# Order of the numerator copy and the scaled state on ScalarE in an mLSTM scan, and the number of its PSUM banks

## Chip, cores and metric

One Trainium2 chip, all 8 of its cores, one program on each. Each core computes one prompt sequence (2048 tokens) and sixteen short sample sequences (8 tokens each); nothing is exchanged between cores. The metric is the device time of the slowest core in microseconds, the median of several executions. Lower is better.

## What is computed

One layer of a hybrid decoder trunk. Two groups of heads read the same normalised input and one projection joins them:

```
xn = rmsnorm(x, g_norm);  proj = xn @ w_in      # xm, zm, om, fh, qh, ih, zh
xc = silu(causal_conv(xm));  q, k from xc, v from xm, per head
# mLSTM, 4 heads, chunk by chunk (state C: 128 x 256, n: 128)
s   = (q k^T) * D
num = s @ v + g * (q @ C);   den = sum(s) + g * (q @ n)
h   = num / max(|den|, exp(-m))
C   = decay * C + (w * k)^T v;   n = decay * n + sum(w * k)
hm  = (layernorm(h) * sigmoid(om) + m_skip * xc) * silu(zm)
# HGRN2, 8 heads: another chunkwise recurrence, gives oh
y = rmsnorm(x + concat(hm, oh) @ w_out, g_final)
```

The outputs are y for prompt and samples and the new states of both recurrences.

## The kernel before

The program is written by hand in five instruction streams (TensorE "PE", VectorE "DVE", ScalarE "ACT", GpSimd "POOL", SyncE "SP"). Each engine works through its stream in order; semaphores are the only ties. The class `Sig` counts a semaphore up in one stream (`up`) and lets another wait for that count (`at`). The class `Ring` hands out PSUM banks in turn: whoever takes a bank waits for the reader of its last contents.

The tokens go in two passes: p = 0 takes tokens 0 to 1023 of the prompt, p = 1 tokens 1024 to 2047 and the 128 sample tokens. A pass has the stages norm, hgrn, mlstm and fin, and every stage ends in a barrier of all five engines (`stage_end`, L296 to L299). The change lies in the stage mlstm alone.

In that stage the mLSTM scan runs over 4 heads of 8 tiles of 128 tokens: a step A is head h = A // 8 and tile i = A % 8, and each engine's stream is written as one loop over A (PE L574, ACT L920, DVE L1442, POOL L1925), with the work of earlier and later steps mixed in at fixed places.

PE, step A, in order: the scores k q^T of the tile (`m_scores`, L509, bank 3); values and keys of the next head's tile A-1 (`tok`, L487 and L491); at some tiles q and k of the next head (`qk`, L477); a group or two of eight matmuls for the output gates z and o (`zo`, `dense`, L605); after a unit is done, transposes of its normalised rows (`m_tr`, L534); in pass 1 two sample sequences (`s_inter`, L551, L554); and last the step's own products (`m_out`): the numerator, masked scores times values (L517) plus q times the scaled state Cd (L520), in the bank of ring N, and the state product (L524) in bank 6. A unit is 4 tiles in pass 0 and 3 in pass 1 (`units`). The tokens, q, k, z, o and the sample products share banks 0 to 2 (ring D), so each of them waits for an eviction on ACT or DVE of three takes before.

ACT, step A: `m_state` (L895) makes Cd of step A from the state CF; `num_copy` (L906) copies the numerator of step A-1 from PSUM to `numh`; then `tok` (L869) evicts the next head's values, `qk` (L851) its q, and `zo` (L881, L883) the gates. In pass 0 the first tile of a head has no Cd.

DVE, step A: in pass 1 the sample states of step A-1 (`s_update`, L1426); the state update CF of step A-1 (`m_update`, L1334); the mask of step A's scores (`m_mask`, L1325); the statistics of the numerator of step A-1 (`stats`, L1350, L1352), which wait for its copy; the scaled keys ktil of the next head (`tok`, L1316); k (`qk`, L1299); and after a unit's last tile, by `post_steps`, the divisors (L1366 to L1374) one step later and the gating (L1387, L1392, some 2.7 us in pass 0) four steps later. POOL takes the roots, the normalised rows (`hidden`, L1883), the skip (L1859) and the last product (L1892) of each unit.

So the recurrence runs from the state product on PE (L524) over CF on DVE to Cd on ACT and the next numerator on PE. Ring N holds one bank, number 4. Bank 5 (ring S) takes the samples' numerators in pass 1 and is free in the scan of pass 0.

Of the kernel before, what the change touches and what calls it, by code (L numbers as in the profile page):

```python
# [60 lines left out]
def build_program(table):  # L61
# [42 lines left out]
    with ExitStack() as st:  # L104
# [3 lines left out]
        def sig(name, step=1):  # L108
            return Sig(nc, st, name, table, step)
# [167 lines left out]
        p_out, a_out, v_out = (sig(n) for n in ("p_out", "a_out", "v_out"))  # L277
# [12 lines left out]
        def tiles(p):  # L290
            return 8 if p == 0 else 9
# [14 lines left out]
        def units(p):  # L306
            return [(0, 512, 0, 4), (512, 512, 4, 8)] if p == 0 else [(0, 384, 0, 3), (384, 384, 3, 6), (768, 384, 6, 9)]

        def unit_of(p, i):
            return i // 4 if p == 0 else i // 3  # L310
# [37 lines left out]
        def zo_groups(p, A):  # L348

            nu = len(units(p))  # L350
            every = [(k, c, w) for k in range(1, 4 * nu) for c in range(2) for w in "zo"]
            per = 2 if p == 0 else 3
            return every[A * per // 2:(A + 1) * per // 2] if p == 1 else every[A:A + 1]
# [33 lines left out]
        def num_slot(p, k, j):  # L387
            return (k % 2) * 4 + j if p == 0 else (k % 3) * 3 + j
# [6 lines left out]
        def tensor_program(e):  # L395
# [115 lines left out]
            def m_out(p, h, i):  # L511
                cs = slice(i * 128, (i + 1) * 128)
                first = p == 0 and i == 0
                b = hbank(ringN, ("n", p, h, i), a_out, p, h, i)
                e.wait_ge(*v_scan.at(p, h, i, "sT"))
                e.wait_ge(*a_proj.at(p, h, "v", i))
                m = e.matmul(banks[b][:, 0:257], lhsT=sTsb[i % 2][:], rhs=v1[:, i, 0:257], start=True, stop=first)  # L517
                if not first:
                    e.wait_ge(*a_scan.at(p, h, i))
                    m = e.matmul(banks[b][:, 0:257], lhsT=qT[:, cs], rhs=Cd[i % 2][:, 0:257], start=False, stop=True)  # L520
                m.then_inc(*p_scan.up(p, h, i, "n"))
                b = hbank(ringC, ("c", p, h, i), v_scan, p, h, i, "CF")
                e.wait_ge(*v_proj.at(p, h, "k", i))
                e.matmul(banks[b][:, 0:257], lhsT=ktil[:, i, :], rhs=v1[:, i, 0:257], start=True, stop=True).then_inc(*p_scan.up(p, h, i, "c"))  # L524
# [85 lines left out]
            def hbank(which, key, reader, *more):  # L610
                b, free = which.take(key, (reader,) + more)
                if free is not None:
                    e.wait_ge(*free[0].at(*free[1:]))
                return b
# [182 lines left out]
        def scalar_program(e):  # L797
# [23 lines left out]
            def gate_in(p):  # L821
                for u, (c0, n, _, _) in enumerate(units(p)):
                    b = ringG.of("gif", p, u)
                    e.wait_ge(*p_gate.at(p, "IF", u))
                    e.activation(out=IG[:, c0:c0 + n], in_=banks[b][0:4, 0:n], func=AF.Identity, bias=bg[:, 0:1]
                                 ).then_inc(*a_gate.up(p, "IG", u))
                    e.activation(out=SPt[:, c0:c0 + n], in_=banks[b][32:36, 0:n], func=AF.Exp, scale=-1.0, bias=bgf[32:36, 1:2]
                                 ).then_inc(*a_gate.up(p, "SP", u))
                W = tiles(p) * 128
                e.wait_ge(*a_gate.at(p, "SP", len(units(p)) - 1))  # L830
                e.activation(out=SPt[:, 0:W], in_=SPt[:, 0:W], func=AF.Ln, bias=one4[0:4, 0:1]).then_inc(*a_gate.up(p, "ln"))
# [12 lines left out]
            def qk(p, h, u):  # L844
                c0, n, t0, t1 = units(p)[u]
                b = ringD.of("q", p, h, u)
                n = min(n, 1024 - c0)
                e.wait_ge(*p_proj.at(p, h, "qT", u))
                if h > 0:
                    e.wait_ge(*p_scan.at(p, h - 1, min(t1, 8) - 1, "n"))  # L850
                m = e.activation(out=qT[:, c0:c0 + n], in_=banks[b][:, 0:n], func=AF.Copy, scale=float(128 ** -0.5))  # L851
                if t1 == 9:
                    if h > 1:
                        e.wait_ge(*v_samp.at(h - 2, "Qp"))
                        e.wait_ge(*p_samp.at(h - 2, "s"))
                    m = e.activation(out=qS[h % 2][:], in_=banks[b][:, n:n + 128], func=AF.Copy, scale=float(128 ** -0.5))
                m.then_inc(*a_proj.up(p, h, "qT", u))
# [13 lines left out]
            def zo(p, k, c, w):  # L871
                sl, n = zo_cols(p, k)
                buf = (zb if w == "z" else ob)[:, sl][:, c * n:(c + 1) * n]
                e.wait_ge(*p_zo.at(p, k, c, w))
                kb = k - (3 if p == 0 else 4)
                if kb >= 0:
                    hb, ub = divmod(kb, len(units(p)))
                    e.wait_ge(*(g_out.at(p, hb, "mix", ub) if w == "z" else v_out.at(p, hb, ub, "t1")))
                src_ = banks[ringD.of("zo", p, k, c, w)][:, 0:n]
                if w == "z":  # L880
                    e.activation(out=buf, in_=src_, func=AF.Silu).then_inc(*a_zo.up(p, k, c, w))  # L881
                else:
                    e.activation(out=buf, in_=src_, func=AF.Tanh, scale=0.5).then_inc(*a_zo.up(p, k, c, w))  # L883

            def m_state(p, h, i):

                if p == 0 and i == 0:
                    return
                if i > 0:
                    e.wait_ge(*v_scan.at(p, h, i - 1, "CF"))  # L890
                if i > 1:
                    e.wait_ge(*p_scan.at(p, h, i - 2, "n"))
                elif h > 0:
                    e.wait_ge(*p_scan.at(p, h - 1, 6 + i, "n"))
                e.activation(out=Cd[i % 2][:, 0:257], in_=CF[:, h, :], func=AF.Copy, scale=DECb[:, h, i:i + 1]).then_inc(*a_scan.up(p, h, i))  # L895

            def num_copy(p, h, i):
                u = unit_of(p, i)
                k = h * len(units(p)) + u
                e.wait_ge(*(p_samp.at(h, "n", 15) if i == 8 else p_scan.at(p, h, i, "n")))  # L900
                kb = k - (2 if p == 0 else 3)
                if kb >= 0:
                    hb, ub = divmod(kb, len(units(p)))
                    e.wait_ge(*g_out.at(p, hb, "hn", units(p)[ub][3] - 1))
                b = 5 if i == 8 else ringN.of("n", p, h, i)
                e.activation(func=AF.Copy, out=numh[:, num_slot(p, k, i - units(p)[u][2]), :], in_=banks[b][:, 0:257]).then_inc(*a_out.up(p, h, i))  # L906

            def mlstm(p):
                nu = len(units(p))
                gate_in(p)  # L910
                for c in range(2):
                    for w in "zo":
                        zo(p, 0, c, w)
                for u in range(nu):
                    qk(p, 0, u)
                gate_out(p)
                for i in range(tiles(p)):
                    tok(p, 0, i)
                e.wait_ge(*a_gate.at(p, "DEC"))
                for A in range(37):  # L920
                    h, i = divmod(A, 8)
                    h2, i2 = divmod(A - 1, 8)
                    if A < 32:
                        m_state(p, h, i)
                    if 0 < A < 33:
                        num_copy(p, h2, i2)
                        if p == 1 and i == 0:
                            num_copy(p, h2, 8)
                    if A > 0 and h2 < 3:
                        tok(p, h2 + 1, i2)  # L930
                    if 0 < h < 4 and i == 0:
                        qk(p, h, QK[p][8])
                    if i in QK[p] and h < 3:
                        qk(p, h + 1, QK[p][i])
                    if p == 1 and i == 6 and h < 3:
                        tok(p, h + 1, 8)
                    for k, c, w in zo_groups(p, A):
                        zo(p, k, c, w)
# [1101 lines left out]
        ringD, ringA, ringO = Ring("D", [0, 1, 2], table), Ring("A", [3], table), Ring("O", [4, 5], table)  # L2040
        ringU, ringT = Ring("U", [6], table), Ring("T", [7], table)
        ringG = Ring("G", [3, 4, 5, 6], table)
        ringN, ringS, ringC = Ring("N", [4], table), Ring("S", [5], table), Ring("C", [6], table)
        with nc.Block() as block:
            block.tensor(tensor_program)
            block.scalar(scalar_program)
# [83 lines left out]
```

## Time and profile before

| | |
|---|---|
| median of 3 runs | 1347.04 us (1346.84 to 1361.17) |
| profiled execution | 1348.18 us |
| its span on the slowest core | 1346.6 us (the cores: 1335.4 to 1346.6) |
| busy: PE, DVE, ACT, POOL | 971.1, 691.8, 541.9, 360.0 us |

The profile is one execution on the slowest core, taken by the hardware profiler. The span runs from the core's first to its last instruction; the time of the execution also has the little around it. "Idle" is the time in which an engine stood before an instruction, and the releaser is the instruction whose signal ended it. A `bank` is a PSUM bank, `s_x` the tile x of the program. PEld is TensorE's weight load, which overlaps its matmuls. Matmuls are pipelined, and a row's duration is longer than the distance to the next one.

### The profile page before, as it was taken

The numbers are of one execution on the slowest core, as the hardware profiler recorded it, in microseconds if no ns is written. First come the engines' busy times: TensorE is split into PE (matmuls) and PEld (weight loads), VectorE is DVE, ScalarE is ACT, GpSimd is POOL, SyncE is SP. The second block draws the span as 40 slices with busy tenths as digits, with TensorE's granted clock in tenths as the row PEclk, the third lists the DMA queues.
The fourth block names the chain that finished last, engine by engine and source line by source line (L and its number), as shares of the span: only waits on it lengthen the run. The fifth ranks groups of instructions, "written<-read, shape, count | busy, mean of one in ns | idle before, by whom it ended". The sixth has DMA issues, their size and how long they took to land.

```text
span 1346.6 us, 22314 instructions; the slowest of 8 cores (1335.4 to 1346.6 us)
## 1 busy us (share of the span) xinstructions
PE 971.1 (72%) x5354; PEld 515.9 (38%) x5354; DVE 691.8 (51%) x1610; ACT 541.9 (40%) x1168; POOL 360.0 (27%) x424
## 2 busy tenths in 40 slices
PE   4189888877677773963988787777746877777397
PEld 4144443433233331422445444444423443433143
DVE  0333555554256554145236666677443576777525
ACT  0345555554354331224554655545334332222023
POOL 2011322222204445000103333323330354444400
PEclk9999999998689885985998989888867888888599
DMA  2806211221332121843143324434234254222183
GB/s 72 198 0 96 46 33 32 43 37 21 53 53 48 32 36 33 182 154 119 39 86 79 68 65 95 96 84 94 33 97 69 84 141 99 79 79 83 62 194 141
DMA packets 78807, 106.36 MB, mean 79 GB/s; under 512 B 4731, under 2 KB 63739, under 8 KB 78558
## 3 DMA queue, kind: packets, MB, share of 16 engines
q0 software_dynamic: 16960, 39.85, 18.8%
q1 hardware_dynamic: 61726, 65.08, 15.5%
q8 instruction: 53, 0.87, 0.3%
q14 instruction: 68, 0.56, 0.1%
HBM read 117.78 MB, written 26.98 MB: 107 GB/s over the span
## 4 chain that ended last, share of the span: by engine, by line
PE 45%; DVE 17%; issue 15%; ACT 9%; DMA 7%; POOL 3%; DVEq 2%; POOLq 1%; ACTq 1%; SPq 0%
PE bank L605 19%; PE bank L774 7%; PE bank L651 4%; DMA s_xt<-x 3%; DVE s_AC L1504 2%; DMA s_woB<-w_out 2%; PE bank L700 2%; PE bank L637 2%; DVE s_t1t L1387 1%; PE bank L445 1%; DVE s_SG L1557 1%; POOL s_SQ L1788 1%; DVE s_CF L1334 1%; DVE s_st L1350 1%; DVE s_t1t L1392 1%
## 5 line engine op out<-in xcount | busy, mean ns | idle before, releaser
L605 PE MATMUL bank<-s_xnT,s_wr 128*128 128x384 bf16 (+1 forms) x1920 | 444.0, 386 | 77.1 <-ACT s_QS L960 25.9
L605 PEld LDWEIGHTS bank<-s_xnT,s_wr 128*128 128x128 bf16 x1920 | 192.8, 106 | 265.4 <-issue 153.4
L1037 ACT ACTIVATE s_Stt<-s_SG,s_Rt 128x128 f32<-128x128 f32 x120 | 48.2, 401 | 206.5 <-DVE s_SG L1557 193.7
L1741 POOL DMA_DIRECT2D s_wr<-w_seq x60 | 35.1, 587 | 218.9 <-PE bank L605 118.8
L1788 POOL TENSOR_TENSOR s_SQ<-s_Oh 128x384 bf16<-128x384 f32 (+1 forms) x40 | 38.5, 962 | 193.4 <-ACT s_Oh L1049 180.0
L1557 DVE SCALAR_TENSOR_TENSOR s_SG<-s_SG,s_Rt,bank 128x128 f32<-128x128 f32 x128 | 43.9, 343 | 74.0 <-PE bank L704 39.0
L895 ACT ACTIVATE s_Cd<-s_CF,s_DECb 128x257 bf16<-128x257 f32 x60 | 30.7, 512 | 113.7 <-DVE s_CF L1334 113.7
L1779 POOL TENSOR_TENSOR s_QMf<-s_QS,s_A 128x512 f32<-128x512 bf16 (+2 forms) x40 | 45.2, 1137 | 102.8 <-ACT s_Rt L991 89.3
L700 PE MATMUL bank<-s_Stt,s_QMf 128*128 128x128 f32 x240 | 59.6, 334 | 12.1 <-ACT s_Stt L1037 12.1
L1504 DVE TENSOR_TENSOR_SCAN s_AC<-s_msk,s_A 128x384 f32<-128x384 bf16 (+1 forms) x40 | 42.4, 1059 | 50.5 <-ACT s_A L978 50.4
L1172 ACT ACTIVATE s_junk<-s_Y 128x512 bf16<-128x512 f32 x34 | 21.4, 630 | 116.4 <-DVE s_Y L1691 116.4
L421 PE MATMUL bank<-s_identb,s_xsb 128*128 128x128 bf16 x136 | 17.2, 306 | 67.1 <-DVE s_xsb L1230 67.1
L1892 POOL TENSOR_TENSOR s_XA<-s_t1t,s_zb 128x768 bf16<-128x768 f32 (+1 forms) x20 | 36.6, 1830 | 97.3 <-DVE s_t1t L1392 63.1
L1691 DVE TENSOR_TENSOR s_Y<-bank,s_Y 128x512 f32<-128x512 f32 x34 | 23.5, 692 | 74.9 <-PE bank L774 49.8
L651 PE MATMUL bank<-s_wr,s_xnT 128*128 128x512 bf16 x272 | 59.0, 379 | 0.0
L696 PE MATMUL bank<-s_vtok,s_ATsb 128*128 128x128 bf16 x128 | 29.5, 230 | 39.8 <-DVE s_ATsb L1548 39.8
L1799 POOL TENSOR_TENSOR s_On<-s_Oh,s_ssh 128x384 bf16<-128x384 f32 (+1 forms) x40 | 38.8, 980 | 67.4 <-ACT s_ssh L1062 59.7
L1350 DVE BATCH_NORM_STATS2 s_st<-s_numh 128x6 f32<-128x256 f32 x68 | 29.0, 427 | 51.7 <-ACT s_numh L906 44.8
L1539 DVE TENSOR_TENSOR s_QM<-s_QS,s_A 128x384 bf16<-128x384 bf16 (+1 forms) x40 | 40.1, 1004 | 27.9 <-ACT s_QS L960 21.0
L1571 DVE SCALAR_TENSOR_TENSOR s_mixB<-bank,s_hncol,s_ZS 128x384 bf16<-128x384 bf16 (+1 forms) x40 | 26.7, 667 | 48.9 <-PE bank L668 48.9
L1548 DVE TENSOR_TENSOR s_ATsb<-bank,s_cmask 128x128 bf16<-128x128 f32 x128 | 36.5, 285 | 28.5 <-PE bank L682 28.0
L700 PEld LDWEIGHTS bank<-s_Stt,s_QMf 128*128 128x128 f32 x240 | 40.8, 213 | 25.6 <-issue 20.2
(256 smaller groups left out, 2045.4 us busy)
## 6 DMA issues: line engine op xcount, KB each, us to landing
s_wr<-w_seq POOLq DMA_DIRECT2D x60, 512.0 KB, 6.2
s_xt<-x SPq DMA_DIRECT2D x17, 512.0 KB, 5.4
s_Y<-x SPq DMA_DIRECT2D x17, 512.0 KB, 13.8
y<-s_Y SPq DMA_DIRECT2D x17, 512.0 KB, 2.7
s_Sst<-sS SPq DMA_DIRECT2D x16, 512.0 KB, 5.1
sSo<-s_Sst SPq DMA_DIRECT2D x16, 512.0 KB, 4.2
s_Cst<-sC SPq DMA_DIRECT2D x16, 512.0 KB, 4.1
sCo<-s_Cst SPq DMA_DIRECT2D x16, 512.0 KB, 2.9
```

The source lines that it names most:

```text
L605: m = e.matmul(banks[b][:, 0:n], lhsT=wr[:, slot, k, :], rhs=xnT[:, k, c0:c0 + n], start=k == 0, stop=k == 7)
L651: m = e.matmul(banks[b][:, :], lhsT=xnT[:, k, i * 128:(i + 1) * 128], rhs=wr[:, s0_:s0_ + 4, k, :], start=k == 0, stop=k == 7)
L700: m = e.matmul(banks[bo][:, oc], lhsT=QMf[h % 2][:, cs], rhs=Stt[i % 2][:], start=False, stop=True)
L774: m = e.matmul(banks[b][:, :], lhsT=src_[:, kc % 8, i * 128:(i + 1) * 128], rhs=wo[:, (kc + 8) % 16, :], start=kc == 0, stop=kc == 15)
L1037: e.activation(func=AF.Copy, out=Stt[i % 2][:], in_=SG[:, h, :], scale=Rt[h % 2][:, i:i + 1]).then_inc(*a_tile.up(p, h, i, "St"))
L1350: e.bn_stats(out=st6[:, i % 2, :], in_=numh[:, num_slot(p, k, j), 0:256]).then_inc(*v_out.up(p, h, i, "st"))
L1504: e.tensor_tensor_scan(out=AC[:, c0:c0 + n], data0=msk64[:, c0:c0 + n], data1=A3[:, c0:c0 + n], initial=0.0, op0=ALU.mult, op1=ALU.add).th ...
L1539: e.tensor_tensor(out=QM[h % 2][:, c0:c0 + n], in0=QS[:, c0:c0 + n], in1=A3[:, c0:c0 + n], op=ALU.mult).then_inc(*v_chain.up(p, h, "QM", u))
L1557: e.scalar_tensor_tensor(out=SG[:, h, :], in0=SG[:, h, :], scalar=Rt[h % 2][:, i:i + 1], in1=banks[ringU.of("u", p, h, i)][:, 0:128], op0= ...
L1779: e.tensor_tensor(out=QMf[h % 2][:, c0:c0 + n], in0=QS[:, c0:c0 + n], in1=A3[:, c0:c0 + n], op=ALU.mult).then_inc(*g_chain.up(p, h, "QMf", u))
L1788: e.tensor_tensor(out=SQ[:, 0:t1 - t0, :], in0=Oh[:, o:o + t1 - t0, :], in1=Oh[:, o:o + t1 - t0, :], op=ALU.mult).then_inc(*g_post.up(p, h ...
L1799: e.tensor_tensor(out=On[u % 2][:, 0:t1 - t0, :], in0=Oh[:, o:o + t1 - t0, :], in1=ssh[:, h % 2, t0:t1].unsqueeze(2).to_broadcast([128, t1 ...
```

## The change

`num_copy` goes ahead of `m_state` in ACT's loop, and ring N becomes a pair of rings, with banks 4 and 5 in pass 0 and bank 4 in pass 1:

```
-                b = hbank(ringN, ("n", p, h, i), a_out, p, h, i)
+                b = hbank(ringN[p], ("n", p, h, i), a_out, p, h, i)
...
-                b = 5 if i == 8 else ringN.of("n", p, h, i)
+                b = 5 if i == 8 else ringN[p].of("n", p, h, i)
...
-                    if A < 32:
-                        m_state(p, h, i)
                     if 0 < A < 33:
                         num_copy(p, h2, i2)
                         if p == 1 and i == 0:
                             num_copy(p, h2, 8)
+                    if A < 32:
+                        m_state(p, h, i)
                     if A > 0 and h2 < 3:
                         tok(p, h2 + 1, i2)
...
-        ringN, ringS, ringC = Ring("N", [4], table), Ring("S", [5], table), Ring("C", [6], table)
+        ringN = [Ring("N0", [4, 5], table), Ring("N1", [4], table)]
+        ringS, ringC = Ring("S", [5], table), Ring("C", [6], table)
```

## Rows read from the trace of the kernel before

**Rows 1.** Busy time of each engine (us, instructions) in the two scans; PEclk, DMA share, GB/s.

```profile
388.50:533.00 144.50, 98.89 (x534) 47.26 (x532) 82.36 (x231) 51.27 (x120) 59.01 (x74) 0.82 0.22 37
1051.50:1274.00 222.50, 150.85 (x834) 80.88 (x832) 152.70 (x393) 60.06 (x153) 101.63 (x121) 0.81 0.31 84
```

**Rows 2.** Waits in pass 0's scan: engine, line, releaser: us in total, times, longest.

```profile
DVE s_st L1350 <- ACT s_numh L906: 23.3, 25, 1.7
...
PE bank L517 <- ACT s_numh L906: 9.7, 4, 4.2
PE bank L605 <- DVE s_ktil L1316: 8.9, 4, 2.9
...
PE bank L477 <- ACT s_v L869: 8.1, 3, 3.6
```

**Rows 3.** Waits in pass 1's scan.

```profile
DVE s_st L1350 <- ACT s_numh L906: 21.5, 24, 1.3
...
PE bank L605 <- DVE s_ktil L1316: 10.0, 6, 2.9
...
PE bank L477 <- ACT s_v L869: 9.1, 8, 2.3
...
PE bank L491 <- DVE s_Cst L1426: 8.3, 5, 2.6
...
PE bank L517 <- ACT s_numh L906: 7.7, 4, 2.3
...
PE bank L554 <- DVE s_ktil L1316: 4.2, 8, 0.6
...
PE bank L487 <- DVE s_ktil L1316: 1.2, 3, 0.5
```

**Rows 4.** Timeline of step 12, pass 0: start us, us, instruction, idle before it and releaser.

```profile
434.38 0.48 DVE L1334 SCALAR_TENSOR_TENSOR s_CF<-s_CF,s_DECb,bank 128x257 f32<-128x257 f32 x1
...
434.77 0.35 DVE L1325 SCALAR_TENSOR_TENSOR s_sTsb<-bank,s_tokS,s_cmask 128x128 bf16<-128x128 f32 x1
435.00 0.51 ACT L895 ACTIVATE s_Cd<-s_CF,s_DECb 128x257 bf16<-128x257 f32 x1 [3.36 <-DVE s_CF L1334]
435.42 0.37 ACT L906 ACTIVATE s_numh<-bank 128x257 f32<-128x257 f32 x1
435.68 0.37 ACT L869 ACTIVATE s_v<-bank 128x256 bf16<-128x256 f32 x1
...
436.02 0.43 DVE L1350 BATCH_NORM_STATS2 s_st<-s_numh 128x6 f32<-128x256 f32 x1 [0.91 <-ACT s_numh L906]
...
436.20 1.01 PE L477 MATMUL bank<-s_xcT,s_wr 128*128 128x512 bf16 x2 [3.60 <-ACT s_v L869]
...
437.22 2.76 PE L605 MATMUL bank<-s_xnT,s_wr 128*128 128x512 bf16 x8
```

**Rows 5.** Timeline, tail of pass 0's scan.

```profile
512.28 0.51 ACT L895 ACTIVATE s_Cd<-s_CF,s_DECb 128x257 bf16<-128x257 f32 x1 [2.04 <-DVE s_CF L1334]
...
512.70 0.37 ACT L906 ACTIVATE s_numh<-bank 128x257 f32<-128x257 f32 x1
...
513.46 0.38 PE L517 MATMUL bank<-s_v,s_sTsb 128*128 128x257 bf16 x1 [0.56 <-ACT s_numh L906]
...
513.63 0.42 PE L520 MATMUL bank<-s_Cd,s_qT 128*128 128x257 bf16 x1
...
514.51 0.48 DVE L1334 SCALAR_TENSOR_TENSOR s_CF<-s_CF,s_DECb,bank 128x257 f32<-128x257 f32 x1 [0.49 <-PE bank L509]
```

**Rows 6.** Timeline, pass 1: a head start and step 10.

```profile
1103.49 1.34 PE L605 MATMUL bank<-s_xnT,s_wr 128*128 128x384 bf16 x7 [2.14 <-DVE s_ktil L1316]
...
1117.15 0.43 DVE L1350 BATCH_NORM_STATS2 s_st<-s_numh 128x6 f32<-128x256 f32 x1 [0.91 <-ACT s_numh L906]
...
1118.36 0.27 PE L554 MATMUL bank<-s_vS,s_Kp 128*128 128x257 bf16 x1 [0.64 <-DVE s_ktil L1316]
```

**Rows 7.** Groups by line: copies, busy us, mean ns, idle before.

```profile
L1430 DVE COPY s_snout<-s_Cst 128x4 f32<-128x4 f32 x16 | 11.5, 719 | 1.6
```

## Prediction

> **What bounds the kernel now.** The change lies in the two mLSTM scans, so I looked first at two windows: pass 0's scan (388.5 to 533 us) and pass 1's (1051.5 to 1274 us), 144.5 and 222.5 us of the span [rows 1]. No engine fills either. PE, the busiest in pass 0, is busy for 98.9 of 144.5 us. In pass 1 DVE (152.7 of 222.5) and PE (150.9) are level. ACT, whose order the change edits, is busy for 51.3 and 60.1. So what counts is who waits for whom, and next I read the waits of the two windows.
>
> There the reader is to see a chain through three engines. DVE stands idle before the batch-norm statistics (L1350) until ACT has copied a numerator out of PSUM: 25 times, 23.3 us in pass 0 [rows 2], 24 times, 21.5 us in pass 1 [rows 3]. PE in turn waits for what DVE does after the statistics (the scaled keys ktil, L1316, whose bank the next group needs), for the values (s_v, L869) that ACT evicts after the copy, and for the copy itself (L517) [rows 2, 3].
>
> The timeline of one step shows why (pass 0, step A=12) [rows 4]. The state update CF comes out of DVE at 434.38, late, because the gating (L1387, L1392) stood before it. Mask at 434.77; ACT starts the scaled state Cd at 435.00, the numerator copy only at 435.42, the values at 435.68. DVE is free when the mask ends (434.77 + 0.35 = 435.12), yet statistics start at 436.02, after 0.91 us of idleness. But the numerator of step 11 was complete before its state product, the matmul from which CF was made: the copy could have run some three microseconds earlier, while ACT idled. So L1350's wait is an artefact of ACT's order.
>
> **The change part by part.** Sums are made against the profiled execution, 1348.18 us (span 1346.6), 1.1 us above the median of the runs shown, 1347.04. No instruction is added or removed.
>
> (a) The copy moves ahead of Cd. Cd starts as before, 0.15 us after CF's end, if ACT is free. The copy takes 0.37 us [rows 4]. It waits for n(A-1); behind it on ACT stand Cd, the values, q and the z/o gates. Since CF(A-1) needs a matmul that PE issues after n(A-1) and then 0.48 us on DVE, the copy should be over before Cd can start: cost 0. The bounds: below, nothing; above, the full 0.37 us in each of 60 steps, 22 us, if PE finished n late every time. I take 0, being nearest to the 3.36 us or so of ACT idleness that row 435.00 ends [rows 4].
>
> (b) The values come one copy earlier, 435.68 - 435.42 = 0.26 us, as Cd goes straight to them [rows 4].
>
> (c) The statistics start when the mask ends, 0.91 us earlier [rows 4], and step 10 of pass 1 shows the same [rows 6], and all of DVE's work behind them in that step moves up by that. Over both passes the ceiling is 23.3 + 21.5 = 44.8 us [rows 2, 3]; the floor is nothing. What matters is where PE (or the next CF) waits for DVE:
>
> Pass 0, before the tail. PE waits for ktil 4 times, 8.9 us, and for s_v 3 times, 8.1 us [rows 2]. Three of the ktil waits (2.9 the longest) are at head starts (A = 8, 16, 24): the statistics one step earlier stand before the gating, so gating, CF and ktil all come 0.91 earlier: 3 x 0.91 = 2.7. Two s_v waits (3.6 each; A = 12, 20) follow a gating too: CF 0.91, and 0.26 for the values, 1.17; L477 goes from 436.20 to 435.0, ktil is then no longer behind it, and the z/o group from 437.22 to about 436.0, or 435.6 if the pair of 512-column matmuls (1.01 us here, at the lower clock level) runs at the higher: 2 x 1.3 = 2.6. The short remainder of both rows (A = 4): 0.26 + 0.36 = 0.6. The other steps with a z/o group run PE through; I count nothing. Together 5.9.
>
> Tail of pass 0 (A = 27 to 31: no tokens, soon no z/o group; 4 waits of L517 for the copy [rows 2]). Here the step is the chain itself: Cd 512.28, copy 512.70 to 513.07, L517 at 513.46, i.e. 0.39 after the copy's end, L520 at 513.63, next CF 514.51 [rows 5]. Without the copy, L520 follows Cd's end at the same distance: 512.28 + 0.51 + 0.39 = 513.18 instead of 513.63, 0.45 earlier a step [rows 5]. Step 27's statistics stand before a gating (0.91, then 0.43 at its Cd: 1.34), step 28's before the divisors (0.64 more, an estimate: the rest of 0.91 hides behind the CF that must wait for its matmul), two plain steps give 2 x 0.45, step 31's statistics stand before the last gating (0.91): 1.34 + 0.64 + 0.90 + 0.91 = 3.8.
>
> Pass 1, heads 0 to 2. Steps where the last thing before the next CF is PE waiting for ktil: the waits on L554 number 8 (4.2 us), those of L605 on ktil 6, L487's 3 (1.2 us) [rows 3]. Six of the eight give 0.9 each (the row at 1118.36: ktil 0.91 earlier, but values only 0.26, and the group between takes 0.1 to 0.2) [rows 6], 5.4; the other two are gated by their own wait or counted below, 0.2. Of the six on L605, three (A = 3, 11, 19) give 0.9, 2.7; the three at head starts follow statistics that wait for nothing now: 0. The three on L487 give 0.7, 0.7 and 0.5, as the values' 0.26 comes in first: 1.9. Of the five on the sample update (L491, 8.3 us) [rows 3] two follow a gating after statistics: 2 x 0.85 = 1.7; the others hang on the keys of the ninth tile and are in the 1.9. Steps with two z/o groups: 0. Together 11.9.
>
> Tail of pass 1: four L517 waits [rows 3] at 0.42 each, 1.7; and statistics before the gatings of A = 25, 27 and 30 and before the sample updates of A = 27 and 28, five times 0.9 less 1.3, an estimate, for the steps in which both act at once, 3.2: 4.9.
>
> (d) The second numerator bank in pass 0. The wait it loosens is copy(A-1) before L517(A); with (a) that copy is over before Cd, which L520 still needs: 0 beyond (a). Above, L517's own 0.1 to 0.2 us in the four tail steps, 0.7 us. Bank 5 is not read by anyone else in this pass's scan.
>
> The Trainium skill (Perfetto Trace Analysis, Optimization Strategy) says that a gap that repeats can mean too few PSUM buffers. By that rule (d) would be the part that gains, up to L517's 9.7 us in pass 0; by the rows the gap ends with a copy that is late for its place in ACT's order, and the sum goes without it.
>
> (e) At the head starts of pass 1 Cd(h,0) needs no CF of this scan and ran before the copies; now it stands behind two, so the values come 0.3 to 0.5 us later there, three times. PE then waits 2.14 us for ktil anyway [rows 6]: cost 0, up to 1.5 us if that cover went.
>
> Sum: 5.9 + 3.8 + 11.9 + 4.9 = 26.5 us, 1348.2 - 26.5 = 1321.7 in the profiled execution, and 1.1 less against the runs: about 1321.
>
> **The rivals.** (R1) Values bind, not statistics: ACT's s_v still follows Cd, and if PE's waits simply change their name to s_v, only 0.26 us is gained at each of L477's 11 waits, 2.9, plus the tails' 8 x 0.43, 3.4: 6.3, so 1341. For it: L477 waits 17.2 us for s_v [rows 2, 3]. Against it: after gatings Cd itself moves, and ktil is released after s_v.
>
> (R2) The clock gives more. The granted clock means 0.82 and 0.81 of full speed in the two scans [rows 1]: over a third of the time at the 1.2 GHz level, after PE has stood idle, as in the step shown, where eight 512-column matmuls take 2.76 us [rows 4]. Shorter waits may spare some of these stretches; if a quarter went, (0.36 x 367 us) / 4 / 2 = 16 us at most, of which PE-bound time is some half: 8 more, 1313. Nor is a loss excluded: a wait that falls elsewhere can bring the low level to another z/o group, about 1.5 us each time.
>
> (R3) Slower: DVE's advanced work meets POOL. DVE's copy of the sample normalisers (L1430, 4 columns) takes 719 ns in the mean [rows 7], twice the 0.35 us of a mask of 128 columns [rows 4]: it stands while POOL runs, 0.37 us or more. Moved DVE instructions meet POOL's multiplies at other places; at 0.37 us each, 72 new meetings on the path (26.5 / 0.37; a little over one in each of the 64 steps) would eat the gain, and from there on it is slower: at three in two steps 96 x 0.37 = 35.5 us lost, 1356. The Trainium skill (SBUF — State Buffer, Who interferes with whom) calls the ports that DVE and GpSimd share an exclusive lock; by that rule a meeting costs all that is left of POOL's instruction, and the row agrees. Against it: POOL's work hangs on the same DVE and PE events and moves with them.
>
> (R4) The reorder does nothing, as ACT gets to the copy no sooner (n late on PE): 1347.
>
> **How the numbers follow.** Forecast as summed: 0.62. R2's gain: 0.14. R1: 0.18. R4: 0.03. R3: 0.03. The likeliest, 1321. The range reaches from 1309 (R2 and a bit) to 1337 (R1 nearly): what it leaves out is the worse half of R1, R3, R4 and the far end of R2. About 1% is what a measurement of this kernel can tell from no change; that is 13.5 us. Forecast and R2 lie beyond it but for some of the former's low end; of R1 most lies within: faster 0.80, same 0.17, slower 0.03.
>
> **What would show it.** L1350's waits for the copy all but gone; Cd still 0.15 us behind CF; L517's waits for the copy gone, L520 waiting for Cd instead; PE's waits for ktil shorter, those for s_v about as many; pass 0's scan near 135 us, pass 1's near 206. Wrong it would be if Cd began late behind the copy, if s_v waits grew by what ktil waits lost, or if statistics waited for something else.

## The result and the profile after

The changed kernel takes 1307.18 us (median of 4 runs, 1305.63 to 1308.47), the one before, run beside it, 1346.94: ratio 0.9706, 95% interval 0.9687 to 0.9725. That is 39.8 us less; the forecast was 26.5 less, 1321 with a range from 1309 to 1337. The direction was right, the size was not: the time lies 1.8 us below the range. A few executions in which the cores of a die ran slower, for either kernel, are left out of all ratios and of the medians in the table of the experiments.

From here on a scan is the stretch from the weight load of the first scores matmul (L509) to the first weight load of the next stage (L774). In the mean of the eight cores pass 0's scan went from 145.8 to 130.1 us and pass 1's from 222.6 to 196.8; the stretch between them stayed (512.4 and 512.0). So all of it lies in the two scans: 15.7 and 25.8 us, against the 9.7 and 16.8 of the forecast's sum. On core 7, the core of the rows before, it is 16.2 and 26.2. (The expectations below quote most of these means 0.8 us too high, as 130.9 and 197.6 for the changed kernel: on two cores the first matmul rows of L774 are missing from the profile.)

The windows of the two scans after, on core 7 (columns as in [rows 1]):

```profile
389.20:518.40 129.20, 89.58 (x533) 47.17 (x534) 81.31 (x231) 51.90 (x120) 58.94 (x74) 0.87 0.24 42
1032.90:1229.60 196.70, 135.44 (x833) 76.60 (x834) 150.62 (x392) 62.96 (x153) 103.01 (x121) 0.88 0.35 95
```

Beside [rows 1] two columns stand out. VectorE's and ScalarE's work stayed as it was; TensorE's busy time fell by 9.3 and 15.4 us for the same matmuls, and its granted clock rose from 0.82 and 0.81 to 0.87 and 0.88. The forecast's sum has no term for that.

The waits after, pass 0's scan (engine, line, releaser: us in total, times, longest):

```profile
DVE s_CF L1334 <- PE bank L509: 26.9, 24, 2.0
...
ACT s_Cd L895 <- DVE s_CF L1334: 13.5, 23, 2.3
...
PE bank L605 <- DVE s_ktil L1316: 6.9, 3, 2.3
PE bank L517 <- DVE s_sTsb L1325: 6.9, 3, 3.1
...
PE bank L477 <- ACT s_v L869: 6.0, 3, 2.8
...
DVE s_st L1350 <- ACT s_numh L906: 1.9, 4, 1.3
```

and pass 1's:

```profile
ACT s_Cd L895 <- DVE s_CF L1334: 46.8, 28, 5.4
...
PE bank L491 <- DVE s_Cst L1426: 11.2, 7, 3.9
ACT s_numh L906 <- PE bank L520: 10.0, 16, 1.0
PE bank L605 <- DVE s_ktil L1316: 8.8, 6, 3.1
PE bank L477 <- ACT s_v L869: 7.8, 9, 1.6
```

The statistics (L1350) no longer stand for the copy: 1.9 us where it was 23.3 [rows 2], and nothing that is listed where it was 21.5 [rows 3]. VectorE's wait for TensorE's state product (CF) grew in pass 0, from 19.1 us (18 times) to 26.9 (24 times). L517 no longer waits for the copy either; in pass 0 the mask of the scores (L1325) ends its wait now. The copy itself waits for its numerator in pass 1 (L520), but the scaled state behind it still waits for CF (46.8 us, 28 times), and starts 0.15 us behind CF's end in 26 of the 28 steps of pass 0, and no later than that in all 28 of pass 1 that need a CF of the scan; so the copy is out of its way.

Step 12 of pass 0 after, beside [rows 4]:

```profile
430.61 0.48 DVE L1334 SCALAR_TENSOR_TENSOR s_CF<-s_CF,s_DECb,bank 128x257 f32<-128x257 f32 x1
...
431.00 0.34 DVE L1325 SCALAR_TENSOR_TENSOR s_sTsb<-bank,s_tokS,s_cmask 128x128 bf16<-128x128 f32 x1
431.23 0.51 ACT L895 ACTIVATE s_Cd<-s_CF,s_DECb 128x257 bf16<-128x257 f32 x1 [2.07 <-DVE s_CF L1334]
431.26 0.42 DVE L1350 BATCH_NORM_STATS2 s_st<-s_numh 128x6 f32<-128x256 f32 x1
431.65 0.36 ACT L869 ACTIVATE s_v<-bank 128x256 bf16<-128x256 f32 x1
```

The statistics start 0.65 us after CF's start, in place of 1.64 (436.02 - 434.38); the scaled state still starts 0.14 after CF's end; the values come 0.42 behind the scaled state's start, in place of 0.68. All three are as forecast.

What was not forecast shows at a head start. TensorE's rows of step 16, pass 0, before:

```profile
449.54 1.29 PE L477 MATMUL bank<-s_xcT,s_wr 128*128 128x512 bf16 x4
453.74 3.57 PE L605 MATMUL bank<-s_xnT,s_wr 128*128 128x512 bf16 x8 [2.91 <-DVE s_ktil L1316]
457.11 0.42 PE L517 MATMUL bank<-s_v,s_sTsb 128*128 128x257 bf16 x1
```

and after:

```profile
445.15 1.14 PE L477 MATMUL bank<-s_xcT,s_wr 128*128 128x512 bf16 x4 [0.18 <-ACT s_ob L883]
448.57 1.89 PE L605 MATMUL bank<-s_xnT,s_wr 128*128 128x512 bf16 x8 [2.28 <-DVE s_ktil L1316]
450.30 0.27 PE L517 MATMUL bank<-s_v,s_sTsb 128*128 128x257 bf16 x1
```

From the start of the eight z/o matmuls to the numerator behind them it took 457.11 - 453.74 = 3.37 us, now 450.30 - 448.57 = 1.73: the group ran at 1.2 GHz and now runs at 2.4. The Trainium skill (TensorE: Matmul & The Clock Gate, Wait — 56ns, not 53.3ns?) gives 426.7 and 215.7 ns from one 512-column matmul to the next at the two levels; the rows agree, 3.37 / 8 = 0.42 and 1.73 / 8 = 0.22. From L517 to L517 the step fell from 8.8 to 6.2 us, 2.6, of which 1.64 is the clock. The rest, about 0.95, is the 0.91 of the forecast.

### The profile page after: what moved, and what is told of

Read it like the earlier page. It is cut to its first block, busy times and chain, and to the rows that moved or that the text cites. A ratio compares the mean times of both kernels' runs of the same rounds, so it can differ in the third digit from the quotient of the medians.

```text
span 1304.4 us, 22312 instructions; the slowest of 8 cores (1290.4 to 1304.4 us)
## 1 busy us (share of the span) xinstructions
PE 949.9 (73%) x5354; PEld 512.1 (39%) x5354; DVE 689.4 (53%) x1610; ACT 545.4 (42%) x1168; POOL 360.9 (28%) x424
## 4 chain that ended last, share of the span: by engine, by line
PE 48%; DVE 18%; issue 15%; ACT 8%; DMA 4%; POOL 3%; DVEq 2%; POOLq 1%; SPq 0%; ACTq 0%
PE bank L605 18%; PE bank L774 9%; PE bank L651 5%; DMA s_xt<-x 2%; DVE s_AC L1504 2%; PE bank L700 2%; PE bank L637 2%; PE bank L445 1%; DVE s_t1t L1387 1%; DVE s_SG L1557 1%; POOL s_SQ L1788 1%; DVE s_t1t L1392 1%; DVE s_Cst L1426 1%; PE bank L421 1%; PE bank L487 1%
## 5 line engine op out<-in xcount | busy, mean ns | idle before, releaser
L605 PE MATMUL bank<-s_xnT,s_wr 128*128 128x384 bf16 (+1 forms) x1920 | 430.5, 378 | 75.4 <-ACT s_QS L960 25.9
L605 PEld LDWEIGHTS bank<-s_xnT,s_wr 128*128 128x128 bf16 x1920 | 189.2, 104 | 252.6 <-issue 135.9
L1334 DVE SCALAR_TENSOR_TENSOR s_CF<-s_CF,s_DECb,bank 128x257 f32<-128x257 f32 x64 | 30.7, 479 | 30.2 <-PE bank L509 26.8
## 6 DMA issues: line engine op xcount, KB each, us to landing
s_wr<-w_seq POOLq DMA_DIRECT2D x60, 512.0 KB, 5.4
s_xt<-x SPq DMA_DIRECT2D x17, 512.0 KB, 4.8
s_Y<-x SPq DMA_DIRECT2D x17, 512.0 KB, 13.6
y<-s_Y SPq DMA_DIRECT2D x17, 512.0 KB, 2.7
s_Sst<-sS SPq DMA_DIRECT2D x16, 512.0 KB, 5.3
sSo<-s_Sst SPq DMA_DIRECT2D x16, 512.0 KB, 4.0
s_Cst<-sC SPq DMA_DIRECT2D x16, 512.0 KB, 4.6
sCo<-s_Cst SPq DMA_DIRECT2D x16, 512.0 KB, 3.0
```

What stands on the lines that cost most here:

```text
L605: m = e.matmul(banks[b][:, 0:n], lhsT=wr[:, slot, k, :], rhs=xnT[:, k, c0:c0 + n], start=k == 0, stop=k == 7)
```

## The experiments

Theory T: the forecast's steps are right as far as waits go, the second bank is worth nothing, and what came beyond the sum is that shorter waits leave TensorE's clock up. Against it stand the banks (B), the waits alone with a clock that only follows (W), ScalarE's own part (V) and the values (R1). Times in the table are medians; scans are means of the eight cores of the profiled execution.

| run | what it is | us | ratio to before (95%) | pass 0 | pass 1 |
|---|---|---|---|---|---|
| before | | 1346.8 | | 145.8 | 222.6 |
| after | the change | 1307.2 | 0.9706 (0.9687-0.9725) | 130.1 | 196.8 |
| e1 | order alone | 1306.1 | 0.9708 (0.9693-0.9724) | 130.6 | 197.1 |
| e2 | bank alone | 1344.7 | 0.9989 (0.9978-1.0) | 144.6 | 222.5 |
| e3 | before, pass 0 filled | 1337.3 | 0.9945 (0.9927-0.9963) | 137.4 | 221.7 |
| e9 | before, both filled | 1332.4 | 0.9886 (0.9845-0.9928) | 137.4 | 214.9 |
| e7 | after, filled | 1300.6 | 0.9662 (0.9645-0.9680) | 128.3 | 194.3 |
| e4 | after, keys late | 1312.8 | 0.9763 (0.9745-0.9780) | 138.5 | 197.7 |
| e8 | after, keys late again | 1309.9 | 0.9733 (0.9718-0.9748) | 137.1 | 198.1 |
| e5 | before, statistics late | 1327.9 | 0.9864 (0.9837-0.9892) | 139.6 | 209.1 |
| e6 | after, statistics late | 1307.6 | 0.9712 (0.9695-0.9729) | 126.3 | 202.8 |
| e11 | after, values first | 1304.6 | 0.9689 (0.9662-0.9716) | 128.5 | 198.6 |
| e10 | e7 and e6's pass 0 | 1298.6 | 0.9644 (0.9601-0.9687) | 125.6 | 192.8 |
| e12 | the same again | 1296.8 | 0.9648 (0.9623-0.9673) | 125.6 | 193.3 |

**The parts of the change (e1, e2).** The order without the bank, and the bank without the order:

```
e1: -  ringN = [Ring("N0", [4, 5], table), Ring("N1", [4], table)]
    +  ringN = [Ring("N0", [4], table), Ring("N1", [4], table)]
e2: m_state again ahead of num_copy, ring N as in the changed kernel
```

> The new order on ScalarE alone: num_copy ahead of m_state in both passes, ring N with bank 4 only in pass 0 too. Theory T (the second bank is worth nothing beside the order, and what came beyond the forecast is TensorE's clock): 1307 to 1309, pass 0's scan on core 7 within 0.7 us of the changed kernel's 129.2, pass 1's 196.7. Rival B (the second bank carries what came beyond the forecast in pass 0, 6.5 us): pass 0's scan 134 to 137, 1313 to 1316. Pass 1 can't differ by either.

> The second numerator bank of pass 0 alone, with the old order on ScalarE. Theory T: only the four waits of L517 in the tail give way, 4 x 0.45 = 1.8 us at most, since the statistics still wait for the late copy: 1345 to 1347, pass 0's scan 143 to 145.5 (before 145.4). Rival B: pass 0's scan shorter by 5 us or more, 1342 or less.

e1 has the whole gain, 0.9708 against 0.9706; e2 has 0.1%, with a time 0.3 us below T's range. B fell. On core 7 e1 missed what T named for pass 0, 132.2 us in place of 129.2; the cores scatter, and four of the eight have 129.2 in e1 and six 129.1 or 129.2 in the changed kernel, the rest 131.7 to 133.7. So the means are compared, 130.6 and 130.1. TensorE's wait of L517 for the copy, 9.7 us before [rows 2], does leave e2's list, but a wait for the mask stands in its place, and the one for ktil is no shorter than before:

```profile
PE bank L605 <- DVE s_ktil L1316: 9.9, 4, 3.2
...
PE bank L517 <- DVE s_sTsb L1325: 8.0, 3, 4.1
```

**The clock, by filling (e3).** In the kernel before, nothing moved; matmuls that nobody reads fill idle time.

```
+  def warm(n):
+      for j in range(n):
+          e.matmul(banks[5][:, 0:512], lhsT=identb[:], rhs=xnT[:, j % 8, 0:512], start=True, stop=True)
...
+  if w == "k" and p == 0 and h > 1 and u == 0:
+      warm(14)
...
+  if p == 0 and A in (8, 16, 24):
+      warm(10)
   for k, c, w in zo_groups(p, A):
```

> The kernel before, order and banks as they were, with matmuls that nobody reads put into TensorE's idle time of pass 0: ten of 512 columns ahead of the z/o group at A = 8, 16, 24 (2.7 to 2.9 us idle there, so they fill some 2.2), fourteen ahead of the key matmuls of A = 12 and 20 (3.6 us idle), all into bank 5, which pass 0's scan doesn't use. No wait of the program is moved. Theory T: the five z/o groups behind them run at the higher clock level: 3.4 to 1.7 us at three head starts, 5.1, and at A = 12 and 20 2.6 to 1.7 and the key pair 0.4 shorter, 2.5: 7.6 us, pass 0's scan 137 to 139 from 145.4, 1339 to 1341. Rival W (time is set by VectorE and ScalarE there, the clock only follows): scan 145 or longer, 1347 or more.

Measured: 1337.3, pass 0's scan 8.4 us shorter in the mean, 137.4 on core 7. T holds for the scan, with a time 2 us below its range; W fell. Step 16 again (lines lie 2 to 8 further down; L566 is the filling, L613 the z/o group, L519 the numerator):

```profile
446.86 2.32 PE L566 MATMUL bank<-s_xnT,s_identb 128*128 128x512 bf16 x10
449.92 1.89 PE L613 MATMUL bank<-s_xnT,s_wr 128*128 128x512 bf16 x8 [0.75 <-DVE s_ktil L1324]
451.65 0.27 PE L519 MATMUL bank<-s_v,s_sTsb 128*128 128x257 bf16 x1
```

The group runs at the higher level, 1.73 us to the numerator, with keys that come no sooner: 449.92 is 4.68 behind that step's scores matmul (445.24), as before (453.74 - 449.05 = 4.69). More work made the kernel faster.

**The clock, by delaying (e4, e8).** The other direction: in the changed kernel the keys come later at three head starts.

```
e4: +  if p == 0 and A in (8, 16, 24):
    +      e.scalar_tensor_tensor(out=junkx[:], in0=xnT[:, 0, 0:512], scalar=1.0, in1=xnT[:, 1, 0:512], ...)
e8: +      two of them, 128 x 128 f32, in0 and in1 a constant
       if A > 0 and h2 < 3:
           tok(p, h2 + 1, i2)
```

> The changed kernel with one more VectorE instruction ahead of the scaled keys at A = 8, 16 and 24 of pass 0 (128 x 512, some 0.6 to 0.7 us, result unread), so that TensorE's waits for ktil of 2.3 us there are again those of before, 2.9. Theory T: each of the three z/o groups falls back to the lower clock level, so a step grows by 0.65 and by 1.7: 3 x 2.35 = 7 us, pass 0's scan 136 from 129.2, time 1314. Rival W: it grows by the delay alone, 3 x 0.65 = 2 us, scan 131, 1309.

> The changed kernel with two more VectorE instructions of 128 x 128 (f32, results unread) ahead of the scaled keys at A = 8, 16 and 24 of pass 0, some 0.6 us together, so that TensorE's waits of 2.3 us there become those of before, 2.7 to 2.9. The earlier delay was 1.6 us and not the 0.65 that was meant. Theory T: the three z/o groups fall back to the lower clock level: 3 x (0.6 + 1.6) = 6.6 us, pass 0's scan 135 to 136 on the cores that had 129, 1313. Rival W: 3 x 0.6 = 1.8, scan 131, 1309.

The delay of e4 was 1.5 us and not 0.65 (why, see the last section); e8's, meant as 0.6, was 1.3. So neither gave the dose that was asked for, but the scan of each tells the theories apart. Step 16 of e4:

```profile
450.76 3.55 PE L606 MATMUL bank<-s_xnT,s_wr 128*128 128x512 bf16 x8 [3.80 <-DVE s_ktil L1317]
454.11 0.34 PE L518 MATMUL bank<-s_v,s_sTsb 128*128 128x257 bf16 x1
```

The wait grew by 3.80 - 2.28 = 1.52 and the group, back at 1.2 GHz, by 3.35 - 1.73 = 1.62. Three times both is 9.4; core 7's scan grew from 129.2 to 138.4, 9.2; the waits alone (W) would be 4.6. In e8 the row of step 8, where the changed kernel waited 2.33 us and took 1.89, is

```profile
417.89 3.56 PE L606 MATMUL bank<-s_xnT,s_wr 128*128 128x512 bf16 x8 [3.66 <-DVE s_ktil L1317]
```

The waits of e8 grew by 3 x 1.32 = 4.0 and core 7's scan by 7.9, to 137.1. The whole time grew by less than the scans did, since the stretch between the scans was 2 to 3 us shorter in both; why stays open. By its time alone, 1309.9, e8 would fit W's 1309; it is the scan, 137.1 against W's 131, and the rows that speak for T.

**With the clock held up in both kernels (e7, e9).** The same filling in the changed kernel, and in both passes of the one before. Then the difference between the two is what the waits give alone.

```
e7: before the keys' matmul of A = 12, 20 (p 0): warm(10); before L491 of A = 7, 15 (p 1): warm(14), warm(9);
    before the z/o group of A = 8, 16, 24 (p 1): warm(6), warm(9), warm(11); into the bank that m_out takes
e9: e3, and in p 1: A = 3, 11, 19 warm(2 or 4) before k and warm(3) before z/o, A = 6, 14, 22 warm(5) before k,
    A = 7, 15, 23 warm(8, 8, 10) before L491, A = 8, 16, 24 warm(8, 10, 9) before z/o; banks 6 and 7,
    before k and L491 behind an added wait until the bank is free
```

> The changed kernel with matmuls of 512 columns that nobody reads, put into the idle time that is left ahead of z/o groups at the lower clock level: ten ahead of the key matmuls of A = 12 and 20 in pass 0, fourteen and nine ahead of the keys' matmul (L491) of A = 7 and 15, six, nine and eleven ahead of the z/o group of A = 8, 16 and 24 in pass 1, into the numerator bank that the step takes later. Theory T: pass 0's scan 2 us shorter (0.75 for each group, the rest for what follows it), pass 1's 4 to 6 (1.3 at A = 7 and 15, 0.5, 1.2 and 1.2 at the head starts): 1299 to 1302. Rival W: 1306 or more, as VectorE bounds pass 1 (150.6 us busy of 196.7).

> The kernel before with the matmuls of the earlier filling in pass 0 and more of them in pass 1, in bank 6 or 7 where it is free: ahead of the key matmuls at A = 3, 11, 19 (two to four) and 6, 14, 22 (five), three ahead of the z/o groups of A = 3, 11, 19, eight to ten ahead of L491 at A = 7, 15, 23 and of the z/o group at A = 8, 16, 24. No engine but TensorE gets work. With the clock held up in both kernels the difference to the filled changed kernel (1301.1; the scans 128.2 and 195.2 us, means of the cores) should be the waits alone. Theory T (the forecast's waits were right, 9.7 us in pass 0 and 16.8 in pass 1, and the rest was clock): pass 0's scan 138, pass 1's 212 (up to 216, since the tail and A = 12 to 14 aren't filled), 1328 to 1332. Rival W (pass 1 is bound by VectorE's waits, its clock costs nothing): pass 1's scan 222 or more, 1338.

e7's time, 1300.6, is within T's range, but its scans are 1.8 and 2.5 us shorter than the changed kernel's, in pass 1 less than the 4 to 6 that T named. e9's time is 0.4 us above T's range; its pass 1, 214.9, is between T's 212 and 216 and far from W's 222.

Pass 0: 137.4 - 128.3 = 9.1 us; the forecast's sum for its waits was 9.7. The clock is not quite equal here: on core 1 the z/o groups take 54.3 us in e7 and 52.8 in e9, so the waits are worth 9 to 11 us. Pass 1: 214.9 - 194.3 = 20.6. Part of it is the filling itself: at A = 11 and 19 of e9 the z/o group starts 4.31 us behind the scores matmul where it was 3.63 before, 0.68 late each; and it moves other steps in both kernels (step 23 of e7 takes 9.8 us from L517 to L517, in the changed kernel 5.7). So the waits of pass 1 are worth some 19 us, an estimate that can be off by a few, and the forecast's 16.8 was about 2 short.

The z/o groups (L605, 224 and 352 matmuls) by themselves, TensorE's busy time in the two scans (core 7; behind it that of their weight loads, then PEclk, DMA share, GB/s), before:

```profile
388.50:533.00 144.50, 60.66 (x224) 21.82 (x224) 0.82 0.22 37
1051.50:1274.00 222.50, 82.00 (x352) 38.10 (x352) 0.81 0.31 84
```

after:

```profile
389.20:518.40 129.20, 55.17 (x224) 20.86 (x224) 0.87 0.24 42
1032.90:1229.60 196.70, 71.10 (x352) 34.75 (x352) 0.88 0.35 95
```

and in e9, the filled kernel before:

```profile
387.80:525.20 137.40, 52.85 (x224) 20.08 (x224) 0.89 0.25 39
1040.30:1257.10 216.80, 70.01 (x352) 34.66 (x352) 0.87 0.32 86
```

The change took 5.5 and 10.9 us out of these groups without touching one of them; the filling alone takes out 7.8 and 12.0.

**The waits: whose are they (e5, e6, e11)?** e5 and e6 move `stats` on VectorE behind `tok` and `qk`, ahead of the divisors, in the kernel before and in the changed one; e11 moves `tok` on ScalarE ahead of `m_state` in the changed one.

```
-  stats(p, h2, i2)          # behind m_mask
   ...
   qk(p, h + 1, QK[p][i])
   ...
+  stats(p, h2, i2)
   for hh, u, d in post_steps(p, A):
```

> The kernel before with its old order on ScalarE; on VectorE the statistics (L1350, L1352) stand behind the scaled keys and k of the step, ahead of the divisors and the gating, so that they no longer hold these up while they wait for the copy. Theory T (what the change gains comes through VectorE, by the statistics that no longer stand, and the clock multiplies it): the steps with keys gain as much as in the changed kernel or more (ktil 0.91 + 0.6 us earlier), the tails, which have no keys and still wait for the copy, gain nothing: pass 0's scan 131 to 135 from 145.4, pass 1's 200 to 207 from 222.9, 1313 to 1322. Rival V (it is ScalarE's own earlier copy and values that gain): 1340 or more.

> The changed kernel with the statistics behind the scaled keys and k on VectorE. Theory T: TensorE's waits for ktil, 6.9 us (3 times) in pass 0 and 8.8 (6 times) in pass 1, shorten by 0.6 each, 5.4 us, and two of the three z/o groups at pass 1's head starts that still run at the lower clock level rise, 1.2 us each: 7 to 8 us together, 1298 to 1302. Rival V (values bind behind the keys there, or the statistics and what follows them come late): 1306 to 1309.

> The changed kernel with the values (tok, L869) ahead of the scaled state on ScalarE too, behind the numerator copy. TensorE still waits 6.0 + 7.8 + 3.4 us for s_v in the two scans. Theory T: at most of these steps ktil is released within 0.7 us behind the values, so that the wait changes its name: 1303 to 1307. Rival R1 (the values bind): most of the 17 us goes, 1292 to 1297. A loss is possible too, where the values stand in the way of a scaled state that is due, 0.37 us each: up to 1315.

e5 gave 1327.9: V fell, but T's numbers (1313 to 1322) were missed too. The scaled keys fill only 0.35 us of the wait, and what comes next on VectorE is the gating, which the statistics still hold up: L1350 in e5's pass 0,

```profile
DVE s_st L1350 <- ACT s_numh L906: 16.5, 23, 1.4
```

16.5 of 23.3 us are left [rows 2], in pass 1 7.3 of 21.5. So this edit took away 6.8 and 14.2 us of the wait and gained 6.2 and 13.5, a little under one for one, clock included. It was no clean test of VectorE's share.

e6 gave 1307.6, in V's range; T's 1298 to 1302 was missed. It shows that what TensorE waits for next differs by pass. Pass 0 gains 3.8 us, as its ktil waits shorten. Pass 1 loses 6.0: its ktil waits of L605 fall from 8.8 to 2.4 us, but a new one stands in their place,

```profile
PE bank L551 <- DVE s_sTs L1400: 7.6, 4, 2.9
```

the sample scores' mask. The swap explains no gain, and most of the loss is clock again: the z/o groups of pass 1 take 74.8 us on core 7, where they took 71.1 in the changed kernel, and its scan grew from 196.7 to 201.6. The groups at the three head starts rose, as T said of two of them (at A = 16 from 2.69 to 1.46 us), but those of A = 6, 9, 14, 20 and 23 fell to the lower level or part of the way (at A = 23 from 2.78 to 4.43). Which wait put them there stays open.

e11 gave 1304.6 (0.9689, its interval overlapping the change's), within T's 1303 to 1307. In pass 0 L477's wait for s_v, 6.0 us, is gone from its list, and L605's for ktil went from 6.9 to 11.7: the wait changed its name. R1 fell.

**Put together (e10, e12).** e7's filling with `stats` behind the keys in pass 0 alone.

> The filled changed kernel with the statistics behind the scaled keys and k in pass 0 alone, where that order gave 3.8 us (pass 1, where it took 6, keeps its own). Theory T: ktil waits of pass 0 shorter by 0.6 at A = 8, 16, 24, which also keeps their z/o groups at the higher clock level to their end; scans 125 to 126 and 195, 1298 to 1299. Rival: the two parts act on the same stretches and don't add, 1301.

> The combined kernel (changed order, filled idle time, statistics behind the keys in pass 0) timed in more rounds. Theory T: its scans add up as they did in the profile (125.6 and 193.6 us, means of the cores, against 130.9 and 197.6 of the changed kernel), so 8 to 9 us below the changed kernel's 1307: 1297 to 1301. Rival: what the scans win comes back elsewhere, 1303 to 1307.

e10's ratio is 0.9644 (0.9601 to 0.9687), its profiled execution 1296.8 us. e12, the same kernel timed in more rounds, has 1296.8 and 0.9648 (0.9623 to 0.9673). It is the fastest of this study, by the ratios 0.6% of the time before (some 8 us) below the changed kernel, intervals apart. Its scans, 125.6 and 193.3, are 4.5 and 3.5 us shorter than the change's.

## Why the prediction was wrong, point by point

- **(a), the copy costs nothing ahead of Cd: right.** Cd starts 0.14 us behind CF's end in step 12, and at the same distance in all but two of pass 0's steps.
- **(b), values earlier by 0.26: right** in that row. In step 11 of pass 1, too, the key pair comes 0.27 earlier: L477 2.00 us behind its scores matmul before, 1.73 after.
- **(c), statistics earlier by 0.91: right as a wait, wrong as a price.** This is the step that failed, as it prices a shorter wait by its length alone and leaves out the group behind it: "Three of the ktil waits ... so gating, CF and ktil all come 0.91 earlier: 3 x 0.91 = 2.7". The three head starts of pass 0 (8.4, 8.8 and 8.7 us from L517 to L517) fell to 6.2 each on core 7, 7.3 together: 0.91 each by the wait and some 1.5 each by the clock. The same term stood too low in pass 1, where three L605 waits were priced at 0.9 (A = 3, 11, 19). At A = 11 TensorE's rows were

```profile
1123.11 5.28 PE L605 MATMUL bank<-s_xnT,s_wr 128*128 128x384 bf16 x16 [0.98 <-DVE s_ktil L1316]
1128.18 0.42 PE L551 MATMUL bank<-s_Cdb,s_QpM 128*128 128x257 bf16 x1
```

  and are

```profile
1097.69 2.76 PE L605 MATMUL bank<-s_xnT,s_wr 128*128 128x384 bf16 x16 [0.41 <-DVE s_ktil L1316]
1100.29 0.27 PE L551 MATMUL bank<-s_Cdb,s_QpM 128*128 128x257 bf16 x1
```

  The group starts 1.0 us earlier in its step, as priced, and is over in 2.60 in place of 5.07, 2.47 more. From L517 to L517 steps 11 and 19 fell by 3.6 and 3.3 us, step 3 by 1.1, for 0.9 each. Steps 12 and 20 of pass 0 (forecast 1.3 each) gave 1.8 and 1.9; A = 4 gave 1.0 for 0.6.
- **Tail of pass 0: somewhat less than said,** 2.9 us between the numerators of steps 25 and 31 and 0.2 behind, for 3.8. The 0.91 before the last gating did not come, and step 30, a plain one for which 0.45 was counted, became 0.2 us longer: the transposes of the normalised rows (L534) stand ahead of its numerator and wait for POOL. Pass 1's tail gave 5.6 us between the numerators of steps 24 and 31, for 4.9.
- **(d), the second bank is worth nothing: right** (e1, e2). The rule of the Trainium skill that was weighed there (Perfetto Trace Analysis, Optimization Strategy) would have put up to 9.7 us on it; e2 measured 0.1% of the time.
- **(e), head starts of pass 1: near enough.** The three waits for ktil there are still 1.86, 2.57 and 3.10 us, so the later values stay covered; but steps 8, 16 and 24 became 0.3, 0.1 and 0.7 us longer on core 7, 1.1 for a forecast of 0 with a bound of 1.5.
- **R2 was the case that came true, and it was sized too low.** It let a quarter of the time at the lower level go, for 8 us, at a chance of 0.14. By the granted clock of the windows that time went from 0.36 x 144.5 + 0.38 x 222.5 = 137 us to 0.26 x 129.2 + 0.24 x 196.7 = 81, by two fifths; and the rows of the z/o groups show where it went, right behind the very waits that (c) shortened. It wasn't a separate event to be given a chance of its own, but a second price on each of those waits.
- **R1, R3 and R4** did not come. As to R3, the mechanism is real: of the sixteen copies of the sample normalisers before [rows 7], eleven took 0.26 to 1.48 us and ended within 0.04 us behind the end of an instruction of POOL, and the other five took 0.17. After the change nine stood so, and the mean is 622 ns in place of 719: fewer such meetings, not more.

In sum, the scans lost 41.5 us: 9 to 11 and some 19 by waits (forecast 9.7 and 16.8), and 5 to 7 and some 7 by the clock (forecast nothing). Against the 13.3 us that the forecast missed stand some 12 to 13 of clock and 2 to 3 of waits, less 1.7 by which the whole time fell short of the scans. The split is an estimate from the filled kernels, good to a few us in pass 1. What remains open is where the 2 us of pass 1's waits were missed.

## What to carry to other kernels

Price a wait of TensorE twice: by its own length, and by the group that follows it if that runs at the lower clock level; here 0.91 us of earlier keys were worth 2.6 at A = 16 of pass 0. A trace tells the candidates: groups of one shape that take twice as long right behind the longest waits. Before counting such a gain or fearing such a loss, fill the idle time with matmuls that nobody reads: filled in both kernels, it separates the clock from the waits to within a few us, and where the waits can't be removed it is a gain by itself (0.55% in e3, 1.1% in e9). And look for an engine that waits for work which another could have done while idle: moving one call on ScalarE gave what a second bank did not.

## What the runs showed that was not expected

**A VectorE instruction stood until POOL's was over.** The added instructions of e4 and e8 were meant to take 0.6 us. Step 16 of e4, POOL and VectorE:

```profile
447.69 2.12 POOL L1895 TENSOR_TENSOR s_XA<-s_t1t,s_zb 128x1024 bf16<-128x1024 f32 x1 [7.43 <-DVE s_t1t L1393]
447.78 0.34 DVE L1326 SCALAR_TENSOR_TENSOR s_sTsb<-bank,s_tokS,s_cmask 128x128 bf16<-128x128 f32 x1
448.05 0.42 DVE L1351 BATCH_NORM_STATS2 s_st<-s_numh 128x6 f32<-128x256 f32 x1
...
448.67 1.69 DVE L1460 SCALAR_TENSOR_TENSOR s_junkx<-s_xnT 128x512 bf16<-128x512 bf16 x1
```

POOL's product ends at 449.81, the added instruction at 450.36: it stood for 1.14 us and then ran for 0.55. In e8 two small ones of 128 x 128 took 1.49 us together beside the same product: the first 1.29, until 0.15 us behind POOL's end, the second 0.28. The mask and the statistics, between POOL's start and its end, took their usual 0.34 and 0.42. The added ones read both inputs from SBUF; the mask reads one of its own from PSUM, and the statistics have only one. That is what the Trainium skill says (SBUF — State Buffer, Who interferes with whom): a VectorE instruction with two SBUF inputs contends with a GpSimd instruction that reads SBUF, one with at most one SBUF input does not, outside the modes that use two ports; the 1.14 us agree. It is the kind of standing that R3 feared, and it sets a price on work that is moved to VectorE: where it lands beside POOL counts, and from which memory it reads.

**The level can change within a group.** With its waits as in the changed kernel, e7's z/o groups of A = 8 and 16 of pass 0 began at the higher level and fell while they ran, 2.33 and 2.30 us in place of 1.89 for eight, and two cores of the changed kernel have 132.1 and 133.7 us in pass 0's scan where the others have 129.1, with 58.1 and 59.5 us in their z/o groups in place of 55.2. Nor does it take the longest waits: at A = 11 of pass 1 before, the group at the lower level stood behind two waits of 1.07 and 0.98 us. What one group behind such a wait does is not certain from the wait alone.
